# Seven-product gate and up: the order of the weight sums and low parts on VectorE, and a buffer for the first pair's weights

### Which function is being tuned?

```python
x = x + concat(o_a, o_r) @ w_out                      # W_out: 1024 x 1024
h = rms_norm(x, g_ffn)
return x + (silu(h @ w_gate) * (h @ w_up)) @ w_down   # 1024 x 2816 twice, 2816 x 1024
```

### What does the change do?

It does the following.

- The first pair of group 0 gets a buffer of its own, `first_raw`, behind a smaller `h_f` (rows 4 to 7 take turns in two places, and `operand` waits for the low part of the row two before). SP loads it right after row 0 of x is added and W_out's units 2 and 3 are requested, ahead of the loads of units 4 to 7. Pair 2 of group 0 then needs no wait for pair 0, and is loaded right behind pair 1.
- DVE makes the first pair's sums S1, S2 behind row 3's gain and S3, S4 behind row 4's. ACT makes its first four high parts ahead of row 6's. DVE makes two low parts ahead of row 6's sums and two behind row 6's square. Between the adds of row 6 and row 7 DVE then has the four low parts, and no longer the four sums.
- Behind row 7's gain DVE's order is: T2's first three rows, row 7's low part, T2's sum for row 7, the square, T2's last row, the other two sums. ACT's square of row 7 is behind `product_1` of the first pair, and the root of the mean square behind both other sums' high parts.
- In group 1 the first pair's order is A11, S1, S2, A12, S4, S3, and all four sums and three low parts stand ahead of the last add of W_down's first half. The slots of the high and low parts are reordered for it.
- In every pair's `steps` on DVE, S1 and S2 of the next pair stand ahead of the low part of A11.

```diff
-        h_f = place("h_f", [P, KD, TOK], F32, A_ACT + 3 * ROW)
+        h_f = place("h_f", [P, KH + 2, TOK], F32, A_ACT + 3 * ROW)
...
+        first_raw = place("first_raw", [P, 2, 2, KH * P], F32, A_FIRST)
...
-        FACTORS = ("A11", "S2", "S1", "A12", "S3", "S4")
+        FACTORS = ("S2", "S1", "A11", "A12", "S3", "S4")
...
-        FIRST_PAIR = ("A11", "S1", "A12", "S2", "S4", "S3")
+        FIRST_PAIRS = (("A11", "S1", "A12", "S2", "S4", "S3"), ("A11", "S1", "S2", "A12", "S4", "S3"))
...
+                for s in range(2):
+                    load_out(2, s)
+
+                wait_apart(sp, (evacuated, U_LAYER * l + U_IN + EV + 1))
+                for i, w in enumerate((w_gate, w_up)):
+                    sp.dma_start(first_raw[:, i].rearrange("p b (k n) -> p (b k) n", n=P),
+                                 w[l].rearrange("(k p) n -> p k n", p=P)[:, :, 0:P]).then_inc(pair_loaded[0], 16)
-                with sp.Fori(1, U_OUT // 2) as c2:
+                with sp.Fori(2, U_OUT // 2) as c2:
...
-                    load_next(Pair(0, 2))
+                    if g:
+                        load_next(Pair(0, 2, g))
+                    else:
+                        for i, w in enumerate((w_gate, w_up)):
+                            load_pair(Pair(0, 2, g), i, w)
...
                     if c + 2 < U_OUT:
                         unit_hi(FIRST_OUT + c + 2)
+                    if c == U_OUT - 2:
+                        first_pair_hi(0, FIRST_PAIRS[0][0:4])
...
                     operand_hi(c)
-                    square_late(c)
-                    if c == U_OUT - 2:
-                        first_pair_hi(0, FIRST_PAIR[0:4])
+                    if c < U_OUT - 1:
+                        square_late(c)
...
                     product_1(first)
                     if g == 0:
+                        square_late(U_OUT - 1)
                         sum_hi(0, slice(KH - 1, KH), 2 * KH - 1)
...
                         sum_hi(1, slice(0, KH), 2 * KH)
+                        sum_hi(2, slice(0, KH), 2 * KH)
                         rms_sqrt(l, 1)
-                        sum_hi(2, slice(0, KH), 2 * KH)
...
+                        if c >= KH + 2:
+
+                            dve.wait_ge(b_lo, PARTS * l + c - 1)
...
                     operand(c)
-                    if c >= KH:
-                        operand_sums(c - KH)
+                    if c in (KH - 1, KH):
+
+                        for i in (1, 2) if c < KH else (3, 4):
+                            weight_sum(0, Pair(0, 0, 0), f"S{i}")
+                    if c == U_OUT - 2:
+                        first_pair_lo(0, FIRST_PAIRS[0][0:2])
                     if c == U_OUT - 1:
                         sum_lo(0, slice(0, KH - 1), 0)
-                    operand_lo(c)
-                    if c == U_OUT - 1:
+                        operand_lo(c)
+                        operand_sum_2(KH - 1)
+                        add_late_square(c)
                         sum_lo(0, slice(KH - 1, KH), 2)
-                    if c:
-                        add_late_square(c)
+                        operand_sums_34(KH - 1)
+                    else:
+                        if c >= KH:
+                            operand_sum_2(c - KH)
+                            operand_sums_34(c - KH)
+                        operand_lo(c)
+                        if c:
+                            add_late_square(c)
                     if c == U_OUT - 2:
-                        for i in range(1, 5):
-                            weight_sum(0, Pair(0, 0), f"S{i}")
-                        first_pair_lo(0, FIRST_PAIR[0:4])
+                        first_pair_lo(0, FIRST_PAIRS[0][2:4])
...
                     if g:
-                        for i in range(1, 3):
+                        for i in range(1, 5):
                             weight_sum(g, first, f"S{i}")
-                        first_pair_lo(g, FIRST_PAIR[0:2])
+                        first_pair_lo(g, FIRST_PAIRS[g][0:3])
                         add_last(U_OUT - 1)
-                        for i in range(3, 5):
-                            weight_sum(g, first, f"S{i}")
-                        first_pair_lo(g, FIRST_PAIR[2:4])
+                        first_pair_lo(g, FIRST_PAIRS[g][3:4])
...
                     def steps(n):
+                        weight_sum(g, n.next(), "S1")
+                        weight_sum(g, n.next(), "S2")
                         follow(n, "A11")
-                        weight_sum(g, n.next(), "S1")
                         corner_21(n.prev())
                         follow(n, "A22")
-                        weight_sum(g, n.next(), "S2")
                         made_16(n)
```

More of the change, by code:

```diff
@@ L326, in next, with raw, h_row @@
             def next(self):
-                return Pair(self.i, self.off + 1)
+                return Pair(self.i, self.off + 1, self.g)
             def prev(self):
-                return Pair(self.i, self.off - 1)
+                return Pair(self.i, self.off - 1, self.g)
             def at(self, name):
                 if self.first:
-                    return FIRST_PAIR.index(name)
+                    return FIRST_PAIRS[self.g].index(name)
                 return self.count(SEVEN, STEPS.index(name) - 1)
-        LAST = Pair(0, FT - 1)
+            def raw(self):
+                return first_raw if self.first and self.g == 0 else pair_raw[self.par]
+        def h_row(c):
+            return c if c < KH else KH + c % 2
         def group_no(l, g):
@@ L814, in first_pair_hi @@
                     for name in names:
-                        even = name in ("A11", "S1") or (name in ("A12", "S2") and g == 0)
+                        even = name in ("S1", "S2", "A11") or (name == "A12" and g == 0)
                         count = U_LAYER * l + (FIRST_DOWN + U_OUT * (g - 1) + RING + (U_OUT - 1 if even else U_OUT))
-                        factor_hi(g, Pair(0, 0), name, (w_used, count))
+                        factor_hi(g, Pair(0, 0, g), name, (w_used, count))
                 for c in range(U_OUT):
@@ L1314, in weight_sum @@
                 def weight_sum(g, n, name):
-                    raw, which = pair_raw[n.par], int(name[1])
+                    raw, which = n.raw(), int(name[1])
                     count = 4 * FT * group_no(l, g)
@@ L1337, in first_pair_lo @@
                     for name in names:
-                        factor_lo(g, Pair(0, 0), name, FIRST_PAIR.index(name))
+                        factor_lo(g, Pair(0, 0, g), name, FIRST_PAIRS[g].index(name))
                 dve.wait_ge(va_out, 32 * l + 32)
@@ L1365, in _ @@
                     nth = FT * group_no(l, g)
-                    first = Pair(0, 0)
+                    first = Pair(0, 0, g)
+                    LAST = Pair(0, FT - 1, g)
                     def product_done(n, name):
@@ L1952, in first_product @@
                             waits += ((b_lo, PARTS * l + NEEDS[name]),)
[L1953 removed]
+                        product(Pair(0, 0, g), name, FIRST_PAIRS[g].index(name), bank, start, *waits)
                     def done(n, more):
                         return nth + n.count(1, more)
[L1958 to L1967 removed]
+                    n = Pair(0, 0, g)
+                    start = {"A11": (BANK_1, True, (evacuated, before + EV - 1)), "S1": (BANK_5, True),
+                             "A12": (BANK_1, False, (p1_out, done(n, 1))), "S2": (BANK_6[0], True, (evacuated, before + EV)),
+                             "S4": (BANK_5, False, (p15_made, done(n, 1))), "S3": (BANK_6[0], False, (p16_made, done(n, 1)))}
+                    for name in FIRST_PAIRS[g]:
+                        first_product(name, *start[name])
+                        if g == 0 and name == "A12":
+                            rms_sums(l, 1, ffn_sq)
                     if g == 0:
```

94 lines of the change are left out of this document (46 added, 48 removed).

### What did one profiled run look like?

The page is one execution under the profiler, slowest core; times in us unless marked ns, Lnnn a source line. Parts: engine busy times, 40 slices in busy tenths (PEclk is TensorE's granted clock), DMA queues, the critical chain, the costliest instruction groups (busy, mean ns, idle before and its releaser), DMA issues.

```text
span 1546.1 us, 30829 instructions
## 1 busy us (share of the span) xinstructions
PE 1473.9 (95%) x11037; PEld 1411.4 (91%) x11037; DVE 1016.6 (66%) x1982; ACT 606.1 (39%) x1064; POOL 43.4 (3%) x83
## 2 busy tenths in 40 slices
PE   6999999998999999999989999999989999999998
PEld 5998889998899999999989988898979999999998
DVE  5347764778898448994262777467879973699833
ACT  4223443444544214542232244434454531354411
POOL 1001100000000000000010011000000000000000
PEclk9999999999999999999999999999989999999999
DMA  6323221222333323323242133112223322333231
GB/s 170 118 69 113 90 65 43 89 82 69 83 82 96 90 74 82 103 79 94 65 138 82 56 117 100 42 49 83 80 81 83 105 83 70 83 106 85 84 94 61
DMA packets 220409, 132.79 MB, mean 86 GB/s; under 512 B 4424, under 2 KB 213504, under 8 KB 220304
## 3 DMA queue, kind: packets, MB, share of 16 engines
q1 hardware_dynamic: 215200, 114.11, 25.9%
q0 software_dynamic: 5008, 17.29, 3.5%
q10 hardware_dynamic: 96, 0.02, 0.0%
HBM read 123.23 MB, written 8.18 MB: 85 GB/s over the span
## 4 chain that ended last, share of the span: by engine, by line
PE 65%; DVE 20%; issue 9%; DVEq 2%; ACT 2%; ACTq 0%; DMA 0%; SPq 0%
PE ps L1552 33%; PE ps L1673 13%; PE ps L1945 7%; DVE sum_S L1327 3%; DVE lo_S L1333 3%; DVE lo_A L1333 3%; DVE work L1411 2%; PE ps L1727 2%; ACT hi_A L811 1%; PE ps L1819 1%; DVE act L1424 1%; PE ps L1834 1%; PE ps L1769 1%; DVE work L1419 1%; DVE p_f L1387 1%
## 5 line engine op out<-in xcount | busy, mean ns | idle before, releaser
L1552 PE MATMUL ps<-act,hi_down 128*128 128x288 f32 x1408 | 244.6, 296 | 0.0
L1552 PE MATMUL ps<-mix,hi_of 128*128 128x288 f32 x1280 | 225.8, 299 | 13.3 <-DVE mix L940 11.4
L1673 PE MATMUL ps<-mix,hi_of 128*128 128x288 f32 x1024 | 211.4, 300 | 0.0
L1552 PEld LDWEIGHTS ps<-act,hi_down 128*128 128x128 f32 x1408 | 207.3, 189 | 0.0
L1552 PEld LDWEIGHTS ps<-mix,hi_of 128*128 128x128 f32 x1280 | 189.9, 190 | 15.4 <-DVE mix L940 11.8
L1945 PE MATMUL ps<-sums_b,hi_S 128*128 128x288 f32 x704 | 150.3, 306 | 23.9 <-DVE p_f L1387 23.5
L1673 PEld LDWEIGHTS ps<-mix,hi_of 128*128 128x128 f32 x1024 | 162.6, 188 | 10.0 <-issue 7.7
L811 ACT ACTIVATE hi_S<-sum_S 128x512 fp32r<-128x512 f32 x176 | 106.4, 628 | 166.5 <-DVE sum_S L1327 93.4
L1945 PE MATMUL ps<-sums_a,hi_A 128*128 128x288 f32 x704 | 144.5, 298 | 7.7 <-DVE sums_a L1299 4.6
L1673 PE MATMUL ps<-mix,lo_of 128*128 128x288 f32 x512 | 150.8, 295 | 0.0
L1552 PE MATMUL ps<-act,lo_down 128*128 128x288 f32 x704 | 150.7, 296 | 0.0
(11 more groups left out here) (225 smaller groups left out, 2678.0 us busy)
## 6 DMA issues: line engine op xcount, KB each, us to landing
raw_of<-in_w_in SPq DMA_DIRECT2D x56, 512.0 KB, 3.7
pair_raw<-in_w_gate SPq DMA_DIRECT2D x44, 512.0 KB, 4.0
pair_raw<-in_w_up SPq DMA_DIRECT2D x44, 512.0 KB, 5.2
raw_down<-in_w_down SPq DMA_DIRECT2D x32, 704.0 KB, 4.5
raw_of<-in_w_out SPq DMA_DIRECT2D x16, 512.0 KB, 3.6
strip_even<-bias_lines POOLq DMA_DIRECT2D x8, 320.0 KB, 4.5
strip_odd<-bias_lines POOLq DMA_DIRECT2D x8, 320.0 KB, 4.9
stage<-in_x_prompt SPq DMA_DIRECT2D x2, 1024.0 KB, 7.1
```

The costliest lines, as they stand in the source:

```text
L1552: last = nc.tensor.matmul(ps[:, bank + half, 0:HALF], weights(w, slot, nk)[:, k, :], src[:, k, part, HALF * half:HALF * half + HALF], star ...
L1673: last = nc.tensor.matmul(ps[:, half_bank(i), 0:HALF], weights(w, n % 2, KD)[:, k, :], mix[:, k, part, HALF * half:HALF * half + HALF], st ...
```

### What were the times without the change?

| | us |
|---|---|
| median of 3 runs | 1545.88 |
| lowest and highest run | 1543.78, 1547.29 |
| the profiled execution | 1548.0 |
| its span from first to last instruction | 1546.1 |

### Did it help?

Run time went down by 2.3%.

The changed kernel takes 1509.17 us (median of 4 runs, 1508.09 to 1511.29) where the kernel before, run beside it, takes 1545.45 us (4 runs, 1543.78 to 1547.29). The ratio is 0.9767, with a 95% interval of 0.975 to 0.9784: 36 us faster. The forecast of 1504.5 us is 4.7 us too low; the result lies inside the range of 1500 to 1514. The profiled execution took 1508.09 us, span 1506.5; against the profiled execution of before that is 39.9 us less.

A forecast was written before the change was run, and what follows sets the result against it. DVE's step, 11.82 us against PE's 11.13, and PE's waits at the groups' starts bound the kernel. Gains of 7.9 + 5.7 and 1.4 + 5.7 a layer, 41.4 in all, and 2.1 off 1548.0 gave 1504.5 us, range 1500 to 1514.

The forecast's parts named there:

- The step: Each pair in DVE's `steps`: two sums fill the wait, 11.82 us becomes 10.69, below PE's 11.13, so PE bounds.
- The order of what is late next: Inside a changed step: DVE waits 0.4 us for PE, at A12's low part, and PE waits for nobody.
- 66 products in 105.0 us: From S3 of pair 1 to a group's end: 110.7 us becomes 105.0, 5.7 less in each of four groups.
- The other value named there: Same 66 products, priced at W_down's 133 ns per matmul: a gain of 5.0 us a group instead of 5.7.
- The seam in group 0: End of W_out to S3 of pair 1: waits of 1.00 and 2.29 us go, S3 comes 7.9 us earlier.
- The seam in group 1: Group 1's start to S3 of pair 1: the 0.56 us wait and its restart go, 1.4 us gained.
- If the clock falls there: Behind PE's 2.7 us wait for S3 of pair 1, group 0: a fall costs 1.4 us a layer; none taken.
- the step from the profiled execution to the median: End of the sum: 2.1 us taken off, as before's profiled 1548.0 us stands above its median of 1545.88.
- The step's wait did move: Rival in DVE's steps: the wait only moves to A12's or S4's low part, only seams gain, 1527 us; chance 0.08.
- The seam lined up: Rival at group 0's start: row 7 is added up to 2.4 us late, giving 1509 to 1515 us; chance 0.09.
- The loads stayed covered: Against the rival that pair loads bound the step, 1577 us at 10 us landing, chance 0.03; cover at least 1 us.

The follow-up runs named there:

- The step alone: Kernel before with only S1 and S2 of the next pair moved ahead of A11's low part in every step: 1521.36 us, ratio 0.9835.
- The old order behind row 7: Changed kernel, but DVE forms all operand sums right behind row 7, ahead of the low part that A12 waits for: 1513.59 us, ratio 0.979.
- the seams alone: Changed kernel with the old order in `steps`, S1 and S2 again behind A11's and A22's low parts: 1535.01 us, ratio 0.9925.
- the late loads: Changed kernel with each pair's load issued some 4 us later, behind A12's low part instead of A22's: 1589.26 us, ratio 1.0271.

### Why was the prediction right, and where it was off?

**The step: right, for DVE to the hundredth.** Forecast 10.69 us for DVE and 11.13 for PE, measured 10.69 and 11.10. The order of what is late next held too: DVE's waits inside the step are at A12's low part (0.33 us, 0.4 forecast). The step alone shows that this part needs nothing of the seam. The operation added to each step, 0.37 us and then 0.7, bounds the reserve that was forecast at 0.44.

**66 products in 105.0 us: right** in three groups of four (105.03, 105.04, 105.04). The other value named there, 5.0 us by W_down's pace, comes out with the 70.41 us that the 528 matmuls take in the chain; the 70.2 us that are quoted give 5.3. That touches only the upper part of the range.

**The seam in group 0: right.** p16 of the first pair was forecast at 368.8 and came at 369.20, with the whole trace 0.3 us later at the end of W_out; S3 at 384.8 came at 385.17. The waits of 1.00 and 2.29 us are gone, and the half clock behind them. The old order behind row 7 brought one of them back at 1.06 us, for the reason that the prediction gave: A12 waits for row 7's low part behind 1.11 us of operand sums.

**The seam in group 1: right**, 1.3 for 1.4 us.

**What failed: "If the clock falls there ... I take no fall, since 2.43 is the nearest row".** It fell in one of two layers, behind waits that differ by 0.01 us (2.62 in layer 0, full; 2.61 in layer 1, half). The price was right: 1.4 us forecast, 1.5 measured (106.51 less 105.03). The choice by the nearest row was not, since the length of the wait doesn't decide it. The rows also held a fall behind S3 that the average over 110.8 us (0.99) nearly hides; the five microseconds behind the wait of 3.76 us in the kernel before show it:

```profile
392.67:397.67 5.00, 5.00 (x27) 5.00 (x28) 5.00 (x10) 2.87 (x7) 0.00 (x0) 0.68 0.77 210
```

It cost nothing there, since DVE set the pace (110.7 us as in group 1, where the clock stayed full). The Trainium skill (TensorE: Matmul & The Clock Gate, section "What's actually happening") says that the switching point isn't tied to the kernel's own start, so the number of slow matmuls differs from run to run. This profile agrees, with one fall in two equal seams. The range that the prediction set beside it, 1504.5 to 1507.3, still lies below the median, for the reason that follows. With one fall in the run the terms sum to 40.0 us, and the profiled execution gained 39.9.

**What failed besides: the step from the profiled execution to the median.** The prediction took off 2.1 us because before's profiled execution stands 2.1 us above its median, as if the changed kernel's would too. It stands 1.1 us below its own. These 3.2 us and the 1.5 of the clock are the 4.7 us that the forecast is too low. Nine other kernels here show that before's profile was the odd one, and the changed kernel's a little: their profiled executions lie between 0.1 us below and 0.7 us above their medians. What those 2.1 us in before's profile were is open: the runs without a profile have no trace, and the mean clock that is on record for each doesn't settle it (0.990 in the profiled one; other runs of this kernel at 0.990 took 1545.3 to 1548.8 us). The runs of the changed kernel spread over 3.2 us, and there the clock goes with it: from first to last instruction 1506.0 and 1506.5 us at 0.997, 1508.0 at 0.996, 1509.7 at 0.994. That fits a differing number of falls; where they lay is not known.

**The rivals.** The step's wait did move, to A12, but into DVE's slack. Its price, 1527 us, was too low: the 7.9 and 1.4 us hold 1.1 us each that the step's new order gives, so the seams alone are 14.2 us and not 18.6 (13.1 between the profiled executions). The seam lined up, row 7's add starting right behind unit 7. The loads stayed covered, but by less than the prediction said ("some 8 us ahead", "covered by at least 1 us"): SP's issue stands 1.2 us behind the start of A22's low part, which leaves some 7.1 us from issue to sum, and the least cover was 0.7 us. Issued some 4 us later they become the bound.

### What carries over to other kernels?

A hand-written order is limited by the wait at its head: work that is ready (here two sums of weights that have landed) goes into the hole ahead of the instruction that waits, and the gain is the hole up to the point where the next engine becomes the bound. Once PE is the bound, whatever PE itself waits for goes to the head of the other engine's order (p16 here, another 9 us by the medians and 11 by the ratios). Make the sum against stretches of the same execution, and don't carry the distance between a profile and its median over to another kernel.

### What was not expected of the hardware?

**Equal waits, unequal clocks.** In the profiles of these kernels PE waited for S3 of pair 1 for 2.60 to 2.64 us eight times, at the same place with the same products ahead of it in the group. Behind three the clock stayed full (2.62 in the changed kernel; 2.61 and 2.63 with the step alone), behind five it stood at half for a part of the next 5 us (2.61 in the changed kernel; 2.61 and 2.62 with the late loads; 2.64 and 2.60 with the old order behind row 7). The seam ahead was not the same in all: with the step alone it holds a wait of some 2.3 us, behind which the clock had fallen already. In the changed kernel and with the late loads it was the same, and of those four three fell. A fall of this size cost 1.5 us where PE is the bound and nothing in three groups where DVE is; the longer one with the seams alone cost 1.0 there. So a small wait can come to cost more than its length once the larger cause is gone.
